# Moving the step widths' products to the entry's end, and four gate units to the head of the recurrence's outputs

## The chip, the core and the metric

The kernel runs as one program on one core of a Trainium2 chip. The metric is the time of one execution on the device in microseconds (us), median of several runs. A profiled execution gives the trace from which the rows below are taken. Its abbreviations: PE is TensorE's matrix multiplication and PEld its weight loads, DVE is VectorE, ACT is ScalarE, POOL is GpSimd, SP the engine that issues the transfers.

## The reference

Two network blocks in sequence, on 512 latent tokens of width 1024 and, in the first block, a context of 256 tokens. The change lies in the first block's mixer:

```python
def branch_inputs(t):
    z, xbc, dt_raw, q, f, v, g = _split(t @ w_in, IN_SIZES)
    xbc = jax.nn.silu(dwconv1d(xbc, conv_w, conv_b))
    ...
dt_l = jax.nn.softplus(lat['dt'][:, :, d] + dt_bias[d])     # step widths, 16 heads x 2 directions
yl_d, _ = ssd_scan(xs, dt_l, a_coef, bm, cm, s_ctx)         # state-space scan, both directions
lf_l, k_l = hgrn_gates(lat['f'][:, :, d], lb, first)        # log_sigmoid(f), sigmoid(-f)
ol_d, _ = gla_scan(q, k_l, v, lf_l, st_ctx)                 # gated linear recurrence, both directions
...
ys = rms_norm(y * jax.nn.silu(z), ssd_nw, SSD_GROUPS)
os_ = rms_norm(o, hg_nw, HG_HEADS) * jax.nn.silu(g)
return jnp.concatenate([ys, os_], -1) @ w_out
```

So `dt_raw` (32 columns) and the two gates `z` and `g` (1024 columns each) are all products of the same input with slices of `w_in`; they may be made wherever there is time, as long as the scan has the step widths and the merge has the gates.

## The kernel before, in words

Products are made in three passes of high and low parts (`three_passes`, lines 249 to 251: high x high, low x high, high x low), so one product of a 128-row piece is three matmuls. The program is a sequence of stages; a stage ends when all its engines have ended. Within a stage each engine runs its own list of instructions in order, and semaphores (`wait_ge`, `then_inc`) tie the lists together. Nothing is scheduled by the hardware or a compiler: the order is what the code writes, plus, in the recurrence's outputs, a small plan.

**The entry** (`entry`, line 1716 on). TensorE multiplies twelve tiles of the columns `xbc`, each for the latent and (ten tiles) the context tokens, and in between sums slabs of the modulation weights (`ada.sums`, L1657). ScalarE evicts each tile (L1900, L1901), VectorE convolves it with four shifted additions (L1938), ScalarE applies Silu (L1860). At the end TensorE turns the rows of modulation sums into columns (`turn(riders, 2)`, L1666) and VectorE adds biases (L1682, L1684). Tile `t` uses PSUM bank `t % 4`; `lat_free` counts evicted tiles. `dt_w` is cast to high and low parts here too, but not multiplied.

**The scan's preparation** (`ssd_prepare`, line 1972). A short load of constants (L3612) separates it from the entry. TensorE multiplies `dt_w` by the inputs, 24 matmuls of 512 columns and 24 of 256; ScalarE copies the sums (`dt_rows`, L2036); TensorE turns them by tokens (L2012), while it also turns `xbc` (L2000); VectorE and ScalarE make softplus and the decays, with Exp and Ln tables (L2040, L2042).

**The recurrence's outputs** (`gla_outputs`, `GatesInOutputs`). Four chunks of 128 tokens; two groups `g` of four heads, nine steps `s` each, written alternately, so 72 steps `i` in a fixed order. In step 0 of a chunk ScalarE makes the sigmoids of a group (`gf`, `gk`, L2869, L2870) and VectorE the first operands (`gkk`, `gq`, L2978, L2980). In steps 1 to 7 VectorE updates `gk` and `gq` by running products of the gates (`gt`), which GpSimd makes level by level (L2923); TensorE multiplies small blocks (L3021, L3032), VectorE merges them; ScalarE weaves (`gw`, L2879) and places the results; step 8 closes the chunk.

Beside that the stage multiplies the gates: 16 slabs of 128 columns, `z` first and then `g`, each eight *units* of three matmuls with 512 columns. Units 0 to 27 are made in the stage before, 28 to 127 here. Half a slab of weights (four units) is loaded (`gate_ring`), cast on ScalarE (`gate_w_high`, L2597), its low part made on VectorE (`gate_w_low`, L2602); a finished slab is evicted with Silu on ScalarE (`evict`, L2612), and the slabs of `z` up to 7 are then multiplied into `y` on GpSimd (`gate_y`, L2617), which is written into the same list as its running products. The plan is a list `until`: how many units are done after step `i`, by the weights in `share`. From it follow the step at which each half is cast (`high_at`), its low part made one step later, the step of each eviction (`evict_at`), and the place of `gate_y`:

```python
self.until = [first + (end - first) * sum(weights[:i + 1]) // sum(weights) for i in range(len(order))]
self.high_at = {h: max(1, finished(stream.per_half * (h - stream.slots + 1)) + 1) for h in self.halves}
self.evict_at = {s: finished(DT * (s + 1)) + 1 for s in range(*self.ends["evicted"])}
while self.multiplied < DT and self.evict_at[self.multiplied] + 2 <= wanted_at:
    self.gate_y(pool, self.multiplied)
```

Of the kernel before, what the change touches and what calls it, by code (L numbers as in the profile page):

```python
# [8 lines left out]
F32 = mybir.dt.float32  # L9
F32R = mybir.dt.float32r  # L10
U32 = mybir.dt.uint32
ALU = mybir.AluOpType
# [5 lines left out]
DT = D // P  # L18
# [11 lines left out]
SSD_HEADS = 16  # L30
# [1595 lines left out]
SPANS = [(0, SEQ), (SEQ, CTX)]  # L1626
XS_T, B_T, C_T = 0, SSD_IN // P, SSD_IN // P + SSD_G
XBC_T = SSD_XBC // P
# [87 lines left out]
def entry(core, w_in, w_dt, h, x, rows, xbc, dt_in, dt_w, ada):  # L1716
# [14 lines left out]
             "steps_high", "cleared", "lit", "bordered", "used", "rows_taken", "turned", "shifted", "formed", "shaped", "fed_high", "fed", "w_high", "w_low",  # L1731
             "lat_done", "ctx_done", "lat_padded", "ctx_padded", "lat_free", "ctx_free", "lat_tapped", "ctx_tapped", "active"]
    with core.room(ctx_in=[P, DT, CTX], xbc_pad=[P, pads, LAT_PAD + CTX_PAD], xbc_ring=[P, 2, DT, P], ada_rows=[P, ADA_W],
# [3 lines left out]
         steps_high, cleared, lit, bordered, used, rows_taken, turned, shifted, formed, shaped, fed_high, fed, w_high, w_low, lat_done, ctx_done, lat_padded,  # L1737
         ctx_padded, lat_free, ctx_free, lat_tapped, ctx_tapped, active) = sems
        piece_in, slab_in, x_in = [piece_in0, piece_in1, piece_in2], [slab_in0, slab_in1], [x_in0, x_in1]
        mods, ring, banks = ada.mods, ada.ring, core.banks  # L1740
# [57 lines left out]
        def _(pe):  # L1798
            def slab(s, first, last):
                for part in range(2):  # L1800
                    n = 2 * s + part
                    pe.wait_ge(piece_in[n % 3], 16 * (n // 3 + 1))
                    ada.sums(pe, sums_bank, n % 3, part, s - first, s == first and part == 0, s == last and part == 1).then_inc(used, 1)

            def turn(count, times):
                pe.wait_ge(rows_taken, times)
                ada.turn(pe, turned_bank, ada_rows, count).then_inc(turned, 1)
# [19 lines left out]
            for t in range(1, XBC_T):  # L1827
                if t >= 2:
                    pe.wait_ge(w_low, t + 1)
                    if t >= 4:  # L1830
                        pe.wait_ge(lat_free, t - 3)
                    for k in range(DT):
                        product(t, k, 0)
                    if t < C_T:
                        pe.wait_ge(ctx_free, t - 1)
                        for k in range(DT):
                            product(t, k, 1)
                for s in behind.get(t, []):
                    slab(EARLY + s, EARLY, LATE - 1)
            turn(riders, 2)  # L1840

# [72 lines left out]
        def _(dve):  # L1914
# [41 lines left out]
            for t in range(XBC_T):  # L1956
                convolve(t)
                if t + 2 < XBC_T:
                    take_low(t + 2)
                if t == 0:  # L1960
                    dve.wait_ge(steps_high, 1)
                    dve.tensor_tensor(dt_w[1][:], dt_in[:], dt_w[0][:].bitcast(F32), ALU.subtract)
            dve.wait_ge(turned, 2)
# [8 lines left out]
def ssd_prepare(core, h, dt_w, rows, xbc, x_tok, b_tok, dt, a, left, faded, grown):  # L1972
# [11 lines left out]
    with core.room(dt_rows=[heads, TOK], a_exp=[P, heads], soft=[P, tiles, heads]) as (by_head, a_exp, soft), \  # L1984
            core.stage("made", "rows_taken", "steps_turned", "biased", "folded", "exp_done", "soft_done", "dt_done", "a_exp_done",
                       "a_done", "summed", "left_done", "exp_left", "turned", "taken") as (
                block, made, rows_taken, steps_turned, biased, folded, exp_done, soft_done, dt_done, a_exp_done, a_done, summed,
                left_done, exp_left, turned, taken):
# [5 lines left out]
        def _(pe):  # L1994
# [7 lines left out]

            for n, (start, size) in enumerate(SPANS):
                for k in range(DT):
                    mm = three_passes(pe, banks[n][0:heads, 0:size], [part[:, k, :] for part in dt_w],
                                      [part[:, k, 0:size] for part in h[n]], k == 0, k == DT - 1)
                mm.then_inc(made, 1)
            for n in range(ahead):
# [18 lines left out]
        def _(act):  # L2027
# [6 lines left out]
            for n, (start, size) in enumerate(SPANS):  # L2034
                act.wait_ge(made, n + 1)
                act.activation(by_head[:, start:start + size], banks[n][0:heads, 0:size], ACT.Copy).then_inc(rows_taken, 1)  # L2036
# [613 lines left out]
class GatesInOutputs(GatePart):  # L2650
# [5 lines left out]
    share = ((4, 4, 4, 4, 2, 2, 2, 0, 0), (4, 4, 4, 4, 2, 2, 2, 0, 4))  # L2656
    per_chunk = 18
    early = 2 * CHUNK
# [7 lines left out]
    def plan(self, order, o_bank, o_taken, o, sems):  # L2666
# [5 lines left out]
        weights = [self.share[g][s] for _, g, s in order]  # L2672
        self.until = [first + (end - first) * sum(weights[:i + 1]) // sum(weights) for i in range(len(order))]
        last = len(order) - 1
# [15 lines left out]
    def pe(self, pe, i):  # L2690
# [10 lines left out]
        if i in self.spread_at:  # L2701
# [9 lines left out]
            mm.then_inc(self.y_spread, 1)  # L2711
        self.units(pe, self.until[i - 1] if i else self.first_unit, self.until[i])

# [76 lines left out]
def gla_outputs(core, q, f, v, o, first, second, stream):  # L2790
# [24 lines left out]
    with core.room(**pair("gw", [P, HALF_HEADS, CHUNK]), **pair("gt", [P, tots]),  # L2815
# [184 lines left out]
        def _(pe):  # L3000
# [23 lines left out]
            def large(c, g, m):  # L3024
# [9 lines left out]
                mm.then_inc(levelled[g], 1)  # L3034

            for i, (c, g, s) in enumerate(order):
                if s == 0:
# [1416 lines left out]
```

## Time and profile before

| | us |
|---|---|
| median of 3 runs | 2775.19 (2770.65 to 2778.4) |
| profiled execution | 2776.33 |
| its span, first to last instruction | 2774.5 |
| entry's last activation to preparation's first | 171.26 to 175.53 |
| outputs: ScalarE's first to last instruction | 637.40 to 821.73 |

The span is what the trace shows; 1.8 us lie around it. In the timelines a row is an instruction, or several alike in a row merged (x8), with its start from the span's beginning, its length, and in brackets how long the engine stood idle before and what ended that. Matmuls overlap, so their rate is read from the distance of starts and not from their length.

### The profile page before, as it was taken

To read this page: it belongs to the slowest core of one execution; us is meant where nothing else is said; L and a number is where in the kernel's file an instruction comes from. 1 tells how busy PE (TensorE), PEld (TensorE's weight loads), DVE (VectorE), ACT (ScalarE), POOL (GpSimd) and SP (SyncE) were. 2 spreads that over 40 slices of the span, in tenths; PEclk is the share of its full clock that TensorE was granted. 3 is DMA by queue.
4 is the path that set the end of the run, shared out by engine and by line. 5 is a ranking of instruction groups with operands and counts; after the bars stand their busy time and mean duration, and the time that the engine had idled before them with its cause. 6 is when DMAs were issued, how large, how long until landed. Compare 5 with 4: busy or idle time off the path is not lost. (4 is left out here: it accounts for less than half of the span.)

```text
span 2774.5 us, 42105 instructions
## 1 busy us (share of the span) xinstructions
PE 2608.0 (94%) x16298; PEld 2036.5 (73%) x16298; DVE 1656.4 (60%) x2629; ACT 1093.6 (39%) x1817; POOL 168.7 (6%) x170
## 2 busy tenths in 40 slices
PE   6978999988889999999998999999899998999998
PEld 3753698876668788887664788878588766888887
DVE  3536512267766588844898798853763776544432
ACT  3441211145563465422534555522321254355521
POOL 0015400012223000000000000000000000000000
PEclk8999999999999999999999999999999998999999
DMA  8734322211114133241110233341431000333232
GB/s 310 247 115 141 133 54 61 68 35 38 44 43 137 54 106 91 83 136 47 49 58 27 72 106 98 91 117 50 135 85 46 3 17 28 89 97 98 83 112 70
DMA packets 382087, 240.99 MB, mean 87 GB/s; under 512 B 7792, under 2 KB 353776, under 8 KB 381936
## 3 DMA queue, kind: packets, MB, share of 16 engines
q1 hardware_dynamic: 381936, 238.89, 28.4%
q8 instruction: 106, 1.74, 0.3%
q14 instruction: 45, 0.37, 0.0%
HBM read 236.24 MB, written 2.10 MB: 86 GB/s over the span
## 5 line engine op out<-in xcount | busy, mean ns | idle before, releaser
L1252 DVE SCALAR_TENSOR_TENSOR ffn_acc<-ffn_pad,cols_sb,ffn_acc 128x512 f32<-128x512 f32 x380 | 263.7, 746 | 32.1 <-ACT ffn_acc L1179 32.1
L249 PE MATMUL bank<-ffn_x_high,pre_high 128*128 128x512 f32 x528 | 207.4, 393 | 4.9 <-DVE ffn_x_low L523 3.5
L251 PE MATMUL bank<-ffn_x_high,pre_low 128*128 128x512 f32 x528 | 205.6, 389 | 0.0
L250 PE MATMUL bank<-ffn_x_low,pre_high 128*128 128x512 f32 x528 | 205.6, 389 | 0.0
L249 PE MATMUL bank<-ffn_x_high,ffn_w_high 128*128 128x512 f32 x528 | 205.5, 389 | 0.0
L250 PE MATMUL bank<-ffn_x_low,ffn_w_high 128*128 128x512 f32 x528 | 205.4, 389 | 0.0
L251 PE MATMUL bank<-ffn_x_high,ffn_w_low 128*128 128x512 f32 x528 | 205.4, 389 | 0.0
L249 PE MATMUL bank<-ffn_h_high,ffn_down_w_high 128*128 128x512 f32 (+1 forms) x546 | 199.6, 366 | 0.5 <-DVE ffn_h_low L1047 0.5
L251 PE MATMUL bank<-ffn_h_high,ffn_down_w_low 128*128 128x512 f32 (+1 forms) x546 | 198.5, 364 | 0.0
L250 PE MATMUL bank<-ffn_h_low,ffn_down_w_high 128*128 128x512 f32 (+1 forms) x546 | 198.5, 363 | 0.0
L812 ACT ACTIVATE ffn_down_w_high<-ffn_down_ring 128x1408 fp32r<-128x1408 f32 (+1 forms) x45 | 60.5, 1344 | 204.9 <-PE bank L251 185.0
L877 DVE TENSOR_TENSOR ffn_down_w_low<-ffn_down_ring,ffn_down_w_high 128x1408 fp32r<-128x1408 f32 (+1 forms) x45 | 71.1, 1581 | 102.4 <-ACT ffn_down_w_high L812 102.4
L1214 DVE TENSOR_TENSOR pre_low<-pre_ring,pre_high 128x1024 fp32r<-128x1024 f32 x60 | 73.3, 1222 | 90.8 <-ACT pre_high L1151 90.1
L1477 DVE SCALAR_TENSOR_TENSOR conf_u<-conf_pad,cols_sb,conf_u 128x512 f32<-128x512 f32 x156 | 117.2, 752 | 11.2 <-ACT conf_u L1443 5.5
L249 PEld LDWEIGHTS bank<-ffn_x_high,pre_high 128*128 128x128 f32 x528 | 99.1, 188 | 32.6 <-DVE ffn_x_low L523 12.1
L249 PEld LDWEIGHTS bank<-ffn_h_high,ffn_down_w_high 128*128 128x128 f32 x546 | 103.0, 189 | 17.6 <-DVE ffn_h_low L1047 0.9
L250 PEld LDWEIGHTS bank<-ffn_h_low,ffn_down_w_high 128*128 128x128 f32 x546 | 103.0, 189 | 16.7 <-issue 0.5
L251 PEld LDWEIGHTS bank<-ffn_h_high,ffn_down_w_low 128*128 128x128 f32 x546 | 103.0, 189 | 16.1
L249 PEld LDWEIGHTS bank<-ffn_x_high,ffn_w_high 128*128 128x128 f32 x528 | 99.1, 188 | 20.9 <-DVE ffn_w_low L1214 0.4
L251 PEld LDWEIGHTS bank<-ffn_x_high,pre_low 128*128 128x128 f32 x528 | 99.1, 188 | 20.7
L251 PEld LDWEIGHTS bank<-ffn_x_high,ffn_w_low 128*128 128x128 f32 x528 | 99.1, 188 | 20.6
L250 PEld LDWEIGHTS bank<-ffn_x_low,ffn_w_high 128*128 128x128 f32 x528 | 99.1, 188 | 20.5
(744 smaller groups left out, 6246.3 us busy)
## 6 DMA issues: line engine op xcount, KB each, us to landing
ada_ring<-in_ada_w SPq DMA_DIRECT2D x48, 1024.0 KB, 6.9
pre_ring<-in_ffn_w_up SPq DMA_DIRECT2D x88, 512.0 KB, 3.7
pre_ring<-in_ffn_w_in SPq DMA_DIRECT2D x44, 512.0 KB, 3.7
ffn_down_ring<-in_ffn_w_down SPq DMA_DIRECT2D x28, 704.0 KB, 4.5
pj_ring<-in_w_in SPq DMA_DIRECT2D x24, 512.0 KB, 3.7
ffn_down_ring<-in_ffn_w_out SPq DMA_DIRECT2D x14, 704.0 KB, 4.2
pre_ring<-in_conf_w SPq DMA_DIRECT2D x18, 512.0 KB, 4.8
gate_ring<-in_mix_w_in SPq DMA_DIRECT2D x32, 256.0 KB, 2.8
```

The costliest lines, as they stand in the source:

```text
L249: pe.matmul(bank, weights[0], acts[0], start=start, stop=False)
L250: pe.matmul(bank, weights[0], acts[1], start=False, stop=False)
L251: return pe.matmul(bank, weights[1], acts[0], start=False, stop=stop)
L812: act.activation(high[n % slots][:, 0:k1 - k0], ring[:, n % 2, 0:k1 - k0], ACT.Copy).then_inc(piece_high, 1)
L877: dve.tensor_tensor(low[n % slots][:, 0:k1 - k0], ring[:, n % 2, 0:k1 - k0], high[n % slots][:, 0:k1 - k0].bitcast(F32), ALU.subtract).the ...
L1214: dve.tensor_tensor(slot(u)[1], ring[:, u % 2], slot(u)[0].bitcast(F32), ALU.subtract).then_inc(low_done, 1)
L1252: dve.scalar_tensor_tensor(out=dst, in0=src, scalar=conv_w(2 * i + j, n), in1=dst, op0=ALU.mult, op1=ALU.add).then_inc(tapped[j], 1)
L1477: dve.scalar_tensor_tensor(out=conv[:, j, :], in0=pad[:, j % pads, n:n + SEQ], scalar=core.col("conf_dw_w", j, n), in1=conv[:, j, :], op0= ...
```

## The change

In the entry, TensorE makes the step widths' products after the last `xbc` tile and before it turns the modulation rows; it waits for the low part of `dt_w` (a new semaphore `steps_split`) and for the two banks it writes to be free. They are gone from the preparation, and with them the wait of ScalarE's copies. In the outputs, TensorE multiplies four units ahead of step 0 (`pe_begin`), and the plan spreads 96 units instead of 100 over the steps, counted from those four.

```diff
--- entry, TensorE
                 for s in behind.get(t, []):
                     slab(EARLY + s, EARLY, LATE - 1)
+            pe.wait_ge(steps_split, 1)
+            for n, (start, size) in enumerate(SPANS):
+                pe.wait_ge(lat_free, XBC_T - 3 + n)
+                for k in range(DT):
+                    three_passes(pe, banks[n][0:2 * SSD_HEADS, 0:size], [part[:, k, :] for part in dt_w],
+                                 [part[:, k, 0:size] for part in h[n]], k == 0, k == DT - 1)
             turn(riders, 2)
--- entry, VectorE
-                    dve.tensor_tensor(dt_w[1][:], dt_in[:], dt_w[0][:].bitcast(F32), ALU.subtract)
+                    dve.tensor_tensor(dt_w[1][:], dt_in[:], dt_w[0][:].bitcast(F32), ALU.subtract).then_inc(steps_split, 1)
--- ssd_prepare, TensorE
-            for n, (start, size) in enumerate(SPANS):
-                for k in range(DT):
-                    mm = three_passes(pe, banks[n][0:heads, 0:size], [part[:, k, :] for part in dt_w],
-                                      [part[:, k, 0:size] for part in h[n]], k == 0, k == DT - 1)
-                mm.then_inc(made, 1)
--- ssd_prepare, ScalarE
-                act.wait_ge(made, n + 1)
--- GatesInOutputs
-    per_chunk = 18
+    per_chunk, lead = 18, 4
-        self.until = [first + (end - first) * sum(weights[:i + 1]) // sum(weights) for i in range(len(order))]
+        begun = first + self.lead
+        self.until = [begun + (end - begun) * sum(weights[:i + 1]) // sum(weights) for i in range(len(order))]
-        self.units(pe, self.until[i - 1] if i else self.first_unit, self.until[i])
+        self.units(pe, self.until[i - 1] if i else self.first_unit + self.lead, self.until[i])
+
+    def pe_begin(self, pe):
+        self.units(pe, self.first_unit, self.first_unit + self.lead)
--- gla_outputs, TensorE
+            gates.pe_begin(pe)
             for i, (c, g, s) in enumerate(order):
```

What this does to the order. On TensorE at the end of the entry, before (`xbc_w` belongs to the last tile, `dt_w` to the step widths, `ada_rows` to the turn, `xbc` and `dt_rows` to the preparation's transposes; the branches part the stages):

```order
L251 MATMUL bank<-h_high,xbc_w_low 128x512
L1666 MATMUL bank<-const_sb,ada_rows 128x12x2 x4
L229 UNCONDITIONAL_BRANCH
L1993 UNCONDITIONAL_BRANCH
L249 MATMUL bank<-h_high,dt_w_high 32x512
...
L251 MATMUL bank<-h_ctx_high,dt_w_low 32x256
L2000 MATMUL bank<-const_sb,xbc 128x128 x12
L2012 MATMUL bank<-const_sb,dt_rows 128x32 x6
```

and now:

```order
L251 MATMUL bank<-h_high,xbc_w_low 128x512
L249 MATMUL bank<-h_high,dt_w_high 32x512
...
L251 MATMUL bank<-h_ctx_high,dt_w_low 32x256
L1666 MATMUL bank<-const_sb,ada_rows 128x12x2 x4
L229 UNCONDITIONAL_BRANCH
L1999 UNCONDITIONAL_BRANCH
L2006 MATMUL bank<-const_sb,xbc 128x128 x12
L2013 MATMUL bank<-const_sb,dt_rows 128x32 x6
```

The 48 products moved across the stage's border, in front of the turn.

On ScalarE at the head of the third chunk of the outputs, before (from the first group's weave to the second group's first weave and beyond; the first `gf`, `gk` below are the second group's):

```order
L2879 ACTIVATE gw_27<-gk_5292 128x512
L2855 ACTIVATE o_hg<-bank 128x4x128
L2597 ACTIVATE gate_w_high<-gate_ring 128x512
L2869 ACTIVATE gf_5291<-f 128x512
L2870 ACTIVATE gk_5293<-f 128x512
...
L2879 ACTIVATE gw_27<-gk_5293 128x512
...
L2597 ACTIVATE gate_w_high<-gate_ring 128x512
L2612 ACT_TABLE_LOAD
L2612 ACTIVATE o_gates<-bank 128x512
```

and now:

```order
L2883 ACTIVATE gw_27<-gk_5293 128x512
L2859 ACTIVATE o_hg<-bank 128x4x128
L2597 ACTIVATE gate_w_high<-gate_ring 128x512
L2612 ACT_TABLE_LOAD
L2612 ACTIVATE o_gates<-bank 128x512
L2873 ACT_TABLE_LOAD
L2873 ACTIVATE gf_5292<-f 128x512
L2874 ACTIVATE gk_5294<-f 128x512
...
L2883 ACTIVATE gw_27<-gk_5294 128x512
```

The eviction stands between the two groups' sigmoids with a table load on either side. The heads of the second and fourth chunk have the same change (slabs 6 and 12, here 9).

On GpSimd in the first chunk of the outputs, before (`gt` are the running products, smaller with each level; `x_sb` is `y` multiplied by a gate):

```order
L2923 TENSOR_TENSOR gt_27<-gf_5291 128x512
L2617 TENSOR_TENSOR x_sb<-x_sb,gate_sb 128x512 x2
L2923 TENSOR_TENSOR gt_27<-gt_27 128x256 x2
L2617 TENSOR_TENSOR x_sb<-x_sb,gate_sb 128x512
L2923 TENSOR_TENSOR gt_27<-gt_27 128x128 x2
L2923 TENSOR_TENSOR gt_27<-gt_27 128x64 x2
L2923 TENSOR_TENSOR gt_27<-gt_27 128x32 x2
L2617 TENSOR_TENSOR x_sb<-x_sb,gate_sb 128x512
L2923 TENSOR_TENSOR gt_27<-gt_27 128x16 x2
```

and now:

```order
L2927 TENSOR_TENSOR gt_27<-gf_5292 128x512
L2617 TENSOR_TENSOR x_sb<-x_sb,gate_sb 128x512 x3
L2927 TENSOR_TENSOR gt_27<-gt_27 128x256 x2
L2927 TENSOR_TENSOR gt_27<-gt_27 128x128 x2
L2617 TENSOR_TENSOR x_sb<-x_sb,gate_sb 128x512
L2927 TENSOR_TENSOR gt_27<-gt_27 128x64 x2
L2927 TENSOR_TENSOR gt_27<-gt_27 128x32 x2
L2927 TENSOR_TENSOR gt_27<-gt_27 128x16 x2
```

Slab 4's multiplication moved in front of the 256-wide level, slab 5's in front of the 64-wide one. In the second chunk slab 7's moved from behind the 256-wide level to in front of it.

## Rows read from the trace of the kernel before

**Rows 1.** The profile page, part 1: busy time, share of the span and instructions by engine.

```profile
PE 2608.0 (94%) x16298; PEld 2036.5 (73%) x16298; DVE 1656.4 (60%) x2629; ACT 1093.6 (39%) x1817; POOL 168.7 (6%) x170
```

**Rows 2.** TensorE timeline, entry's end: start us, us, line, operation, xcount, [idle before, releaser].

```profile
165.69 0.39 PE L251 MATMUL bank<-h_high,xbc_w_low 128*128 128x512 f32 x1
168.44 1.90 PE L1666 MATMUL bank<-const_sb,ada_rows 128*128 128x24 f32 x8 [2.36 <-ACT ada_rows L1846]
175.56 0.60 PE L249 MATMUL bank<-h_high,dt_w_high 128*32 128x512 f32 x1 [5.22 <-PEq L227]
...
178.10 0.48 PE L249 MATMUL bank<-h_high,dt_w_high 128*32 128x512 f32 x1
...
182.33 0.28 PE L249 MATMUL bank<-h_ctx_high,dt_w_high 128*32 128x256 f32 x1
...
185.09 1.47 PE L2000 MATMUL bank<-const_sb,xbc 128*128 128x128 f32 x12
```

**Rows 3.** One stretch: PE, PEld, DVE, ACT, POOL busy (xcount), granted clock, DMA share, GB/s.

```profile
175.50:178.10 2.60, 2.54 (x7) 1.03 (x7) 0.00 (x0) 1.51 (x2) 0.00 (x0) 0.50 0.00 0
```

**Rows 4.** Timeline of ScalarE from the entry's end into the preparation.

```profile
170.54 0.72 ACT L1860 ACTIVATE xbc<-xbc,cols_sb 128x512 f32<-128x512 f32 x1 [2.16 <-DVE xbc L1938]
175.53 1.28 ACT L2033 ACT_TABLE_LOAD   x1 [4.26 <-PEq L227]
...
182.53 0.59 ACT L2036 ACTIVATE dt_rows<-bank 32x512 f32<-32x512 f32 x1 [5.48 <-PE bank L251]
185.29 0.37 ACT L2036 ACTIVATE dt_rows<-bank 32x256 f32<-32x256 f32 x1 [2.17 <-PE bank L251]
...
187.87 0.36 ACT L2040 ACTIVATE soft<-soft 128x192 f32<-128x192 f32 x1 [0.57 <-DVE soft L2058]
```

**Rows 5.** Timeline of VectorE in the recurrence's outputs, the rows with an idle time that matters.

```profile
660.68 0.77 DVE L2950 TENSOR_TENSOR gk<-gk,gt 128x512 f32<-128x512 f32 x1 [1.64 <-POOL gt L2923]
...
671.66 0.42 DVE L2950 TENSOR_TENSOR gk<-gk,gt 128x256 f32<-128x256 f32 x1 [1.45 <-POOL gt L2923]
...
685.62 0.69 DVE L2978 TENSOR_TENSOR gkk<-gk 128x512 f32<-128x512 f32 x1 [2.17 <-ACT gk L2870]
...
694.76 1.41 DVE L2950 TENSOR_TENSOR gk<-gk,gt 128x512 f32<-128x512 f32 x1 [2.27 <-POOL gt L2923]
...
705.10 0.77 DVE L2950 TENSOR_TENSOR gk<-gk,gt 128x512 f32<-128x512 f32 x1 [1.65 <-POOL gt L2923]
...
729.43 0.69 DVE L2978 TENSOR_TENSOR gkk<-gk 128x512 f32<-128x512 f32 x1 [1.32 <-ACT gk L2870]
...
782.31 0.69 DVE L2978 TENSOR_TENSOR gkk<-gk 128x512 f32<-128x512 f32 x1 [0.78 <-ACT gk L2870]
```

**Rows 6.** Two stretches of the outputs, columns as in group 3.

```profile
738.30:768.20 29.90, 29.76 (x452) 24.28 (x445) 17.67 (x35) 18.44 (x45) 0.00 (x0) 1.00 0.16 40
782.30:815.20 32.90, 28.98 (x514) 20.97 (x514) 32.68 (x59) 19.77 (x40) 7.91 (x11) 0.95 0.19 51
```

**Rows 7.** Line L1666's instructions, late form: ns min/median/max, first and last start us.

```profile
L1666 PE MATMUL bank<-const_sb,ada_late x8: 182/262/263, 322.2 to 322.9; 128*128 128x16 f32 x8
```

**Rows 8.** Timeline of VectorE at the entry's end.

```profile
170.83 0.16 DVE L1682 SCALAR_TENSOR_TENSOR mods<-bank,cols_sb 128x16 f32<-128x16 f32 x1
```

**Rows 9.** Timeline of TensorE at the head of the recurrence's outputs.

```profile
640.37 0.66 PE L3021 MATMUL bank<-o_hg,gkk 128*32 128x32 f32 x32 [4.95 <-DVE gkk L2978]
```

**Rows 10.** Timeline of GpSimd in the first chunk of the outputs.

```profile
658.81 1.38 POOL L2617 TENSOR_TENSOR x_sb<-x_sb,gate_sb 128x512 f32<-128x512 f32 x1 [5.92 <-ACT gate_sb L2612]
```

**Rows 11.** Timeline of ScalarE in the second chunk of the outputs.

```profile
683.40 0.62 ACT L2869 ACTIVATE gf<-f 128x512 f32<-128x512 f32 x1
...
689.29 0.62 ACT L2597 ACTIVATE gate_w_high<-gate_ring 128x512 fp32r<-128x512 f32 x1
689.93 1.28 ACT L2612 ACT_TABLE_LOAD   x1
691.22 0.60 ACT L2612 ACTIVATE gate_sb<-bank 128x512 f32<-128x512 f32 x1
```

More of the change, by code:

```diff
@@ L1731, in entry @@
              "steps_high", "cleared", "lit", "bordered", "used", "rows_taken", "turned", "shifted", "formed", "shaped", "fed_high", "fed", "w_high", "w_low",
-             "lat_done", "ctx_done", "lat_padded", "ctx_padded", "lat_free", "ctx_free", "lat_tapped", "ctx_tapped", "active"]
+             "lat_done", "ctx_done", "lat_padded", "ctx_padded", "lat_free", "ctx_free", "lat_tapped", "ctx_tapped", "active", "steps_split"]
     with core.room(ctx_in=[P, DT, CTX], xbc_pad=[P, pads, LAT_PAD + CTX_PAD], xbc_ring=[P, 2, DT, P], ada_rows=[P, ADA_W],
@@ L1737, in entry @@
          steps_high, cleared, lit, bordered, used, rows_taken, turned, shifted, formed, shaped, fed_high, fed, w_high, w_low, lat_done, ctx_done, lat_padded,
-         ctx_padded, lat_free, ctx_free, lat_tapped, ctx_tapped, active) = sems
+         ctx_padded, lat_free, ctx_free, lat_tapped, ctx_tapped, active, steps_split) = sems
         piece_in, slab_in, x_in = [piece_in0, piece_in1, piece_in2], [slab_in0, slab_in1], [x_in0, x_in1]
@@ L1984, in ssd_prepare @@
     with core.room(dt_rows=[heads, TOK], a_exp=[P, heads], soft=[P, tiles, heads]) as (by_head, a_exp, soft), \
-            core.stage("made", "rows_taken", "steps_turned", "biased", "folded", "exp_done", "soft_done", "dt_done", "a_exp_done",
+            core.stage("rows_taken", "steps_turned", "biased", "folded", "exp_done", "soft_done", "dt_done", "a_exp_done",
                        "a_done", "summed", "left_done", "exp_left", "turned", "taken") as (
-                block, made, rows_taken, steps_turned, biased, folded, exp_done, soft_done, dt_done, a_exp_done, a_done, summed,
+                block, rows_taken, steps_turned, biased, folded, exp_done, soft_done, dt_done, a_exp_done, a_done, summed,
                 left_done, exp_left, turned, taken):
```

## The prediction, made before the changed kernel was run

> **What bounds the kernel now.** I read the page's busy times first: TensorE is busy for 2608.0 of 2774.5 us [rows 1], so over the whole program only work taken off TensorE's idle places can pay, and what counts is where the two changed places wait. Then I read the timelines of both places, engine by engine, and asked at each idle time who ended it.
>
> At the entry's end TensorE issues its last product at 165.69, waits 2.36 us for ScalarE's copy, turns eight small rows until 170.34 and is then idle for 5.22 us until the preparation begins at 175.56 [rows 2]. The preparation's first 2.60 us run at a granted clock of 0.50, the 1.2 GHz level [rows 3]: the products of the step widths start there after that pause. What follows is a chain: products, ScalarE's two copies, transposes, VectorE, ScalarE's exponential at 187.87 [rows 4].
>
> In the recurrence's outputs TensorE isn't the bound in three of the four chunks. VectorE steps through them and waits in two kinds of places [rows 5]: four times for GpSimd's running products (gt), and at the head of the second, third and fourth chunk for ScalarE's sigmoids of the second head group (gk). Only in the third chunk, where the squares are counted, is TensorE itself full: 29.76 us busy of 29.90 [rows 6].
>
> **The entry's part.** 24 products of 512 columns and 24 of 256 move in front of the turn of the modulation rows. At the 2.4 GHz level 18 of the wide ones take 182.33 - 178.10 = 4.23 us, 0.235 each [rows 2], so 24 take 5.64; the narrow ones take 185.09 - 182.33 = 2.76. They follow the last product without a pause, so I price all at the fast level: 165.92 + 8.40 = 174.32. That is past ScalarE's copy and past the convolution, so only a part of them is hidden: ScalarE's last activation, which ends the entry today, is over at 171.26 [rows 4].
>
> The turn comes after them. It took 1.90 us before [rows 2]; the eight of the late turn, after a busy TensorE, start within 0.7 us of each other and last 0.26 [rows 7], so 0.96. I take 0.96, because TensorE comes from full work here too, and keep 1.90 as the other end. VectorE's biases ended at 170.99 [rows 8], 0.65 after the turn. The entry then ends at 174.32 + 0.96 + 0.65 = 175.93, which is 4.67 later than before, and with the same 4.27 us between the stages (171.26 to 175.53) the preparation starts at 180.20.
>
> There ScalarE finds its sums ready. Table load 1.28 plus the small exponential and the two copies, for which I take 1.1 from the copies' 0.59 and 0.37 [rows 4], give 182.6 in place of 185.66. TensorE's first twelve transposes, 1.47 us before, stand ahead of those of the step widths and now follow a pause like the one that ended at 175.56, so I double them: 183.1. The exponential came 2.78 us after the start of those transposes; now 180.20 + 2.78 + 1.47 + 0.5 for the six small ones at the slow level = 184.9. Gain: 187.87 - 184.9 = 3.0 us. If the turn stays at 1.90 it is 2.0, if more transposes run slow 1.0; if none does, 3.5 at most. I take -3.0. No DMA moves; the load of constants between the stages is inside the 4.27.
>
> **The outputs' part.** Three matmuls a unit, four units: twelve matmuls at the head, 12 x 0.43 = 5.1 us if all at the slow level (the first wide products of the preparation start 0.42 apart, 175.56 to 178.10 with six of them). TensorE was idle for 4.95 us there [rows 9], but part of that lies before the stage begins, so its first small products come up to 2 us late. VectorE, which is busy with the second group's products then, has no need of them earlier. Taken at 0, between -1 and +1.
>
> What the four units cost elsewhere comes by the plan. Everything that hangs on finished units (casting a slab, evicting it with Silu, GpSimd's multiplication by it) is placed one or two steps sooner, at its new place in each engine's queue. Three such moves matter.
>
> (a) GpSimd. The multiplication by slab 6's gate no longer holds the second chunk's products up, and the one of slab 5 no longer the first chunk's last ones. VectorE's four waits, 1.64 + 1.45 + 2.27 + 1.65 = 7.0 us [rows 5], go in their present places. But slab 4's now stands ahead of the second level of products in the first chunk, slab 5's ahead of the fourth, and slab 7's ahead of the second level in the second chunk. GpSimd waits in such a place until ScalarE has evicted (5.92 us in the row for slab 4) [rows 10], and all products queue behind. A new wait of VectorE in three places, each priced as the mean of the four old ones, 1.75: +5.3.
>
> (b) ScalarE. Evictions 6, 9 and 12 move from behind the second group's sigmoids to between the two groups' in the second, third and fourth chunk. Silu and sigmoid need different tables, so each move puts load, eviction, load in front of four sigmoids: 1.28 + 0.60 + 1.28 and the gaps, the row of one switch being 689.93 to 691.22 [rows 11], = 3.2 us. In the fourth chunk a cast of 0.52 moves ahead of them too: 3.7. VectorE already waits for exactly these sigmoids (2.17, 1.32, 0.78 us idle, all released by ScalarE's gk) [rows 5], so nothing is there to hide them. Behind VectorE's first operation on them queue all of its updates of both groups, and TensorE's small products wait for those. In the fourth chunk VectorE is busy 32.68 of 32.90 us afterwards [rows 6]; in the third TensorE is full: neither gives anything back. +3.2, +3.2, +3.7 = +10.1. The removed loads (one a chunk, later, beside VectorE's work) and the ones that come instead I count as even, up to +0.6 the other way.
>
> The Trainium skill ("ScalarE: Activation LUTs", section "What ACT_TABLE_LOAD costs") gives a switch 1.283 us of load and 1.38 of drain, 2.66 together. The trace has the load between a cast that ends at 689.91 and an eviction at 691.22 and shows no drain; by the page each move would cost 5.9 and the sum would be 8.3 higher.
>
> (c) The last step multiplies two units instead of three, behind the last attention products: -0.70 (three matmuls of 0.235).
>
> Sum: -3.0 + 0 - 7.0 + 5.3 + 10.1 - 0.7 = +4.7. The profiled execution took 2776.33 us, 1.14 over the median of 2775.19; it gives 2781.0, and on the median, which I predict, 2779.9. About 0.3%, 8.3 us, is what can be told from no change, so this is "no change".
>
> **Rivals.**
> Slower: GpSimd's queue becomes the bound of the first two chunks. With slab 4's and slab 7's gates ahead of the second level, VectorE's wait holds ScalarE's eviction and GpSimd's wait in one circle. For it: 5.92 us of wait at GpSimd, of which 1.64 reached VectorE only since that level was already done. Against: the evictions come sooner by a step or two. If each of the three waits is 3.3 (twice 1.64) the outputs gain +4.6, and if the entry gives only 1.0, another +2.0: 2779.9 + 6.6 = 2786.5. It decides once two of the three waits exceed 3 us.
> A little faster: the new places cost VectorE nothing, since GpSimd gets through its products between evictions: -5.3, and -0.5 at the entry: 2774.1.
> Faster: the sigmoids of the second group have slack that the rows don't show, so that (b) is free as well and the old waits go: -7.0 - 0.7 - 3.0 = -10.7, 2764.5. Against it are the three rows with gk as the releaser.
> The drain of the page: an eviction pair at 5.9 us: 2779.9 + 8.3 = 2788.2. Against: the gap of 1.29 in the row.
>
> **How the numbers follow.** Forecast 0.56, with its own range 2775 to 2784; GpSimd the bound 0.20; a little faster 0.14; faster 0.06; drain 0.04. Slower by over 8.3 us (above 2783.5): most of 0.20, all of 0.04 and the edge of the forecast: 0.24. Faster (below 2766.9): 0.05. Within: 0.71. The range that leaves out the far half of the slower cases and the faster one is 2771 to 2786.5; the runs of before lie 2770.65 to 2778.4, so some of that is scatter.
>
> **What will show it.** Entry: the step widths' products directly behind 165.69 at 0.23 us spacing, preparation starting near 180.2, exponential near 185. Outputs, counted from the stage's start: VectorE's gk waits 3 us longer in the second to fourth chunk, six table loads beside them; no wait of VectorE for gt before the first chunk's last level, where 1.45 stood, but new ones at the second level of the first and second chunk. Wrong if the gk waits don't grow, if the waits for gt sum to much less than 5 or more than 10 us, or if the preparation starts after 182.

## The result and the profile after

The changed kernel takes 2796.11 us, median of 4 runs (2793.49 to 2798.91), against 2776.80 for the kernel before, 4 runs on the same chip: 1.0071 times as long, 95% interval 1.0056 to 1.0086. The forecast was 2779.9 and "no change"; it is 19 us slower. The profiled spans differ by 17.3 us (2791.8 and 2774.5). The page's row on TensorE, which answers to [rows 1], has the same work at 11.6 us more:

```profile
PE 2619.6 (94%) x16298; PEld 2046.3 (73%) x16298; DVE 1657.5 (59%) x2629; ACT 1101.2 (39%) x1823; POOL 167.4 (6%) x170
```

**The entry went as forecast.** TensorE's timeline, for [rows 2]; columns as there:

```profile
174.41 0.96 PE L1666 MATMUL bank<-const_sb,ada_rows 128*128 128x24 f32 x8
...
180.39 2.79 PE L2006 MATMUL bank<-const_sb,xbc 128*128 128x128 f32 x12 [5.01 <-PEq L227]
```

The turn lasts 0.96, the preparation begins at 180.35 (forecast 180.20), and its twelve transposes take 2.79 where they took 1.47, as forecast. ScalarE there, for [rows 4]:

```profile
184.78 0.36 ACT L2040 ACTIVATE soft<-soft 128x192 f32<-128x192 f32 x1 [0.73 <-DVE soft L2058]
```

The exponential starts at 184.78 in place of 187.87: 3.1 us gained, forecast 3.0. ScalarE's first instruction of the scan, the next stage, comes 3.1 earlier too (195.75, 198.83 before).

**The outputs went wrong.** They took 185.36 us before and 209.00 after: 23.6 more, where the forecast's terms for the outputs sum to 7.7 (all but the entry's -3.0). Here is each chunk as a window, from its first sigmoid to the next chunk's, columns as in [rows 3] (length, PE, PEld, DVE, ACT, POOL busy, granted clock, DMA). The kernel before:

```profile
637.40:679.40 42.00, 33.70 (x605) 25.13 (x606) 31.56 (x56) 26.36 (x53) 14.83 (x16) 0.92 0.20 52
679.40:723.22 43.82, 37.46 (x629) 28.16 (x628) 30.66 (x61) 26.61 (x54) 11.40 (x14) 0.96 0.15 38
723.22:776.63 53.41, 47.86 (x739) 39.49 (x738) 34.20 (x69) 35.76 (x72) 9.88 (x12) 1.00 0.15 37
776.63:822.76 46.13, 38.24 (x629) 28.62 (x629) 35.73 (x63) 27.17 (x54) 9.45 (x12) 0.96 0.13 36
```

And the changed kernel:

```profile
634.11:679.64 45.53, 37.29 (x617) 28.04 (x618) 32.38 (x57) 26.66 (x53) 14.11 (x16) 0.93 0.20 54
679.64:725.97 46.33, 37.00 (x626) 28.10 (x625) 30.49 (x61) 29.50 (x56) 11.42 (x14) 0.93 0.14 36
725.97:792.26 66.29, 57.44 (x733) 47.43 (x732) 33.38 (x67) 38.08 (x74) 9.42 (x12) 0.82 0.10 25
792.26:843.11 50.85, 38.18 (x626) 28.46 (x625) 36.57 (x64) 29.55 (x56) 9.42 (x12) 0.93 0.12 33
```

The chunks grew by 3.5, 2.5, 12.9 and 4.7 us. Read the clock beside the length: in the third chunk it fell from 1.00 to 0.82, and TensorE's busy time rose by 9.6 us for work that is the same but for a few units. VectorE's waits there, which answer to [rows 5]:

```profile
657.01 0.98 DVE L2954 TENSOR_TENSOR gk<-gk,gt 128x512 f32<-128x512 f32 x1 [1.85 <-POOL gt L2927]
...
665.93 0.69 DVE L2954 TENSOR_TENSOR gk<-gk,gt 128x512 f32<-128x512 f32 x1 [1.52 <-POOL gt L2927]
...
689.18 0.69 DVE L2982 TENSOR_TENSOR gkk<-gk 128x512 f32<-128x512 f32 x1 [5.49 <-ACT gk L2874]
...
704.82 0.99 DVE L2954 TENSOR_TENSOR gk<-gk,gt 128x512 f32<-128x512 f32 x1 [3.24 <-POOL gt L2927]
...
735.52 0.69 DVE L2982 TENSOR_TENSOR gkk<-gk 128x512 f32<-128x512 f32 x1 [4.65 <-ACT gk L2874]
...
801.78 0.69 DVE L2982 TENSOR_TENSOR gkk<-gk 128x512 f32<-128x512 f32 x1 [4.63 <-ACT gk L2874]
```

Its waits for the sigmoids (gk) at the heads of chunks 2 to 4 are 5.49, 4.65 and 4.63 in place of 2.17, 1.32 and 0.78, together 10.5 longer: term (b), forecast 10.1. ScalarE in the second chunk shows the reason; [rows 11] is the same eviction before, behind the sigmoids:

```profile
683.75 1.28 ACT L2612 ACT_TABLE_LOAD   x1
685.05 0.60 ACT L2612 ACTIVATE gate_sb<-bank 128x512 f32<-128x512 f32 x1
685.66 1.28 ACT L2873 ACT_TABLE_LOAD   x1
686.96 0.63 ACT L2873 ACTIVATE gf<-f 128x512 f32<-128x512 f32 x1
```

Load 1.28, eviction 0.60, load 1.28 and the next sigmoid. VectorE's waits for GpSimd (gt) are 1.85, 1.52 and 3.24, together 6.6: term (a), forecast 5.3 against the old 7.0.

What the forecast hadn't in it is on TensorE. In the first chunk, where [rows 9] shows the head before, in the changed kernel:

```profile
639.07 0.54 PE L3025 MATMUL bank<-gq,gw 128*32 128x32 f32 x32 [1.52 <-DVE gq L2984]
...
643.18 0.80 PE L249 MATMUL bank<-h_high,gate_w_high 128*128 128x512 f32 x1 [3.57 <-ACT gate_sb L2612]
...
646.04 0.66 PE L3025 MATMUL bank<-o_hg,gkk 128*32 128x32 f32 x32
```

The first step's unit is the first of slab 4 and needs the bank of slab 2, so it waits 3.57 us for ScalarE's eviction of slab 2 (gate_sb). Behind it in TensorE's queue stand the second group's first levels, which begin at 646.04, 11.93 us after the stage's first sigmoid (634.11). In the kernel before they began 8.40 us after it (637.40), with no such wait:

```profile
645.80 0.48 PE L3021 MATMUL bank<-o_hg,gkk 128*32 128x32 f32 x32
```

ScalarE's side in the changed kernel:

```profile
641.24 1.28 ACT L2612 ACT_TABLE_LOAD   x1
642.53 1.09 ACT L2612 ACTIVATE gate_sb<-bank 128x512 f32<-128x512 f32 x2
...
649.86 0.63 ACT L2597 ACTIVATE gate_w_high<-gate_ring 128x512 fp32r<-128x512 f32 x1 [5.67 <-PE bank L251]
```

The eviction comes at 642.53, behind all eight sigmoids and a table load. ScalarE, queued on a weight copy for slots that TensorE's products free, then waits 5.67 us for them. The granted clock is no difference here: from 642 to 646 it was 0.51 in the kernel before and is 0.57 here. The third chunk differs in it. There [rows 6] showed a full TensorE at clock 1.00; after, one window of it:

```profile
768.50:782.50 14.00, 14.00 (x78) 12.03 (x79) 2.19 (x5) 8.60 (x27) 0.00 (x0) 0.51 0.08 19
```

TensorE is busy 14.00 us of 14.00 and runs at 0.51.

After the outputs the changed kernel is 20.4 us late, at the end 17.3. Between, 4.5 us are regained in code that is the same in both: 209.35 us at granted clock 0.96 before (from 1941.76), 204.86 at 0.98 after (from 1961.70), with the same 941 matmuls. Such stretches differ from profile to profile: from 1813 to 2346 the kernel before took 533.0 us, the twelve other profiles of this study 526.9 to 532.7 for the same work. A few us of whole time are therefore not told apart by one profile; what follows goes by the windows of the outputs.

### The profile page after: what moved, and what is told of

It reads as the page before. It is cut to its first block and busy times, and to the rows that moved or that the text cites. A ratio compares the mean times of both kernels' runs of the same rounds, so it can differ in the third digit from the quotient of the medians.

```text
span 2791.8 us, 42112 instructions
## 1 busy us (share of the span) xinstructions
PE 2619.6 (94%) x16298; PEld 2046.3 (73%) x16298; DVE 1657.5 (59%) x2629; ACT 1101.2 (39%) x1823; POOL 167.4 (6%) x170
## 5 line engine op out<-in xcount | busy, mean ns | idle before, releaser
L249 PEld LDWEIGHTS bank<-ffn_h_high,ffn_down_w_high 128*128 128x128 f32 x546 | 103.0, 189 | 17.3 <-DVE ffn_h_low L1047 0.5
L251 PEld LDWEIGHTS bank<-ffn_x_high,ffn_w_low 128*128 128x128 f32 x528 | 99.1, 188 | 20.4
```

The lines of the kernel that those rows point to most:

```text
L249: pe.matmul(bank, weights[0], acts[0], start=start, stop=False)
L251: return pe.matmul(bank, weights[1], acts[0], start=False, stop=stop)
```

## The experiments

The theory formed from the two traces: beside the sigmoids' 10.5 us, the excess is TensorE's clock, which falls behind waits that the new plan makes. The rivals: the order of work on ScalarE makes the third chunk long, and the clock is only a mark of it; or the earlier start of the stage shifts the slow stretches.

### entry_alone

```diff
-    per_chunk, lead = 18, 4
+    per_chunk, lead = 18, 0
```

> The step widths' products at the entry's end, and the outputs as they were before the change (no units at their head). The theory now held (the whole loss sits in the outputs' new order): 3 us faster than before, about 2773.7, with the outputs' stage at 185.4 us as before. Rival (the earlier start alone puts TensorE's slow stretches elsewhere, and part of the 23.6 us by which the outputs grew comes from that): the outputs' stage is longer than 190 us here, and the time is 2778 or more.

Measured: median 2770.05, ratio to the kernel before 0.9980 (0.9963 to 0.9996). The outputs:

```profile
636.32:821.91 185.59, 157.38 (x2596) 121.50 (x2597) 132.25 (x246) 116.02 (x230) 45.58 (x54) 0.96 0.16 40
```

185.59 us: the earlier start alone does nothing to them.

### head_alone

The changed kernel's outputs with the old entry and preparation.

```diff
-    per_chunk = 18
+    per_chunk, lead = 18, 4
...
+            gates.pe_begin(pe)
             for i, (c, g, s) in enumerate(order):
```

> The four units at the head of the outputs with the plan that follows from them, and the step widths' products where they were before. Theory now held: outputs' stage near 209 us as in the changed kernel, against 185.4, so 20 to 24 us slower than before, about 2799. Rival (the shift by 3 us has a part in it): outputs' stage under 200 us, about 2785 to 2790.

Measured: 2795.82, ratio 1.0071 (1.0048 to 1.0095). The outputs:

```profile
641.78:850.92 209.14, 170.19 (x2596) 131.90 (x2597) 132.91 (x246) 124.00 (x236) 44.42 (x54) 0.89 0.14 36
```

209.14 us though they start 7.7 us later than in the changed kernel. The loss is the outputs' plan, and the shift has no part in it.

### evictions_behind

```diff
+        self.evict_at = {s: at + (at > 1 and at % self.per_chunk == 0 and at <= last) for s, at in self.evict_at.items()}
```

> The changed kernel, with the evictions of slabs 6, 9 and 12 one step later, so that they stand behind the second group's sigmoids and not between the two groups'. Slow-clock theory (the wait between the sigmoids leaves TensorE idle, its clock falls, and the third chunk's other 9.5 us are that): the 10.4 us between the sigmoids go and most of the 9.5 us of the third chunk with them, 17 to 20 us, about 2777 to 2779. Rival (the third chunk's other 9.5 us come from the order of the later evictions and weight copies on ScalarE, and the slow clock there is only their mark): the 10.4 us go and no more, about 2786. Recorded forecast's sizes: minus 10.1, 2786.

Measured: 2776.42, ratio 1.0008 (0.9994 to 1.0021), 19.7 below the changed kernel. Its four chunks:

```profile
635.42:680.97 45.55, 37.28 (x617) 28.06 (x618) 32.40 (x57) 26.70 (x54) 14.13 (x16) 0.93 0.20 54
680.97:721.48 40.51, 34.92 (x626) 26.63 (x625) 31.69 (x61) 26.66 (x54) 12.55 (x14) 1.00 0.17 41
721.48:776.38 54.90, 48.59 (x733) 40.22 (x732) 33.35 (x67) 35.10 (x71) 9.43 (x12) 0.97 0.12 31
776.38:822.77 46.39, 36.04 (x626) 27.00 (x626) 36.34 (x64) 26.93 (x53) 9.43 (x12) 1.00 0.13 36
```

The third chunk falls by 11.4, of which 3.3 lie between the sigmoids; the second, at 40.51, is now 3.3 shorter than before the change, since its waits for gt there, 2.27 and 1.65 us before, are down to one of 0.6. The first keeps its 45.5. The fourth, at 46.39, gets back 4.5 of the 4.7 by which it had grown.

### filled

```diff
+                if s == 0 and c and g:
+                    pe.wait_ge(att_taken[g], 6 * c)
+                    fill(pe, core, level_bank(g, 0), 5)
                 if s == 0:
                     small(c, g, 0)
```

> The changed kernel, with five products of a constant (128x512, 0.593 us each at full clock, 3.0 us) on TensorE in each of chunks 2, 3 and 4, where it waits for the second group's sigmoids; their output is overwritten. They shorten no wait of another engine. Slow-clock theory: TensorE's clock stays at its upper level in chunk 3, and the time falls by 5 to 9.5 us, to 2787 to 2791. Rival (order of work on ScalarE): no gain, 0 to 2 us slower, 2796 to 2798, even where the clock comes out higher.

Measured: 2785.93, ratio 1.0036 (1.0014 to 1.0058), 10 us below the changed kernel; but the ten times lie between 2782.03 and 2801.36, three of them above 2795. The products stand at the heads of the second, third and fourth chunk. TensorE's row of them in the third:

```profile
732.49 4.45 PE L257 MATMUL bank<-const_sb 128*128 128x512 f32 x10
```

The third chunk:

```profile
725.57:784.91 59.34, 53.08 (x746) 42.28 (x745) 33.69 (x68) 37.87 (x74) 9.43 (x12) 0.97 0.11 28
```

Each of the five useless products is two matmuls in the trace, so that they take 4.45 us and not the 3.0 expected. They bring 6.95 us in this chunk, with the evictions where they were and the wait for gk as long (20.7 us in all eight, 20.3 in the changed kernel). The clock is 0.97 in place of 0.82, and TensorE's busy time is 4.4 us shorter although 4.45 of it are new. So of the 9.6 us that the wait doesn't account for, 6.95 are the clock and not the order on ScalarE; the other 2.6 stay unexplained here. Since the second chunk has such products too, filled doesn't say which of them act on the third.

### ninth_behind

```diff
+        self.evict_at[9] += 1
```

> The changed kernel with eviction 9 alone moved behind the second group's sigmoids of chunk 3. Slow-clock theory: chunk 3 goes from 66.3 us to 55 as in evictions_behind (of these 11.4 only 3.3 lie between the sigmoids), the others stay at 45.5, 46.3 and about 51; time 11 us below the changed kernel, about 2785. Rival (the clock in chunk 3 depends on what chunks 1 and 2 did, through the distance to TensorE's earlier work): chunk 3 gets back the 3.3 us only, about 2793.

Measured: 2788.41, ratio 1.0056 (1.0037 to 1.0075). The third chunk:

```profile
727.80:782.65 54.85, 48.55 (x733) 40.21 (x732) 33.33 (x67) 35.05 (x71) 9.43 (x12) 0.97 0.12 31
```

One eviction moved by one place gives the chunk 11.4 us back, as the theory had it; the others stay at 44.3, 45.6 and 51.2. In whole time less of it is seen: 13.7 us above the kernel before (2774.74 in these runs), 5.6 better than the changed kernel's 19.3, where 11 were expected.

### first_steps_at_head

```diff
-        self.until = [begun + (end - begun) * sum(weights[:i + 1]) // sum(weights) for i in range(len(order))]
+        self.until = [max(begun, first + (end - first) * sum(weights[:i + 1]) // sum(weights)) for i in range(len(order))]
```

> The changed kernel, but the four units at the head are those of the first two steps, and every later step keeps the units it had before the change, so that evictions and weight copies stand where they stood before (but for eviction 3 and weight copy 10, one step earlier). The head's own worth is what is measured. Theory: with no unit waiting for slab 2's bank in the first step, the first chunk takes 42 us as before the change, up to 2 us less or more, the other chunks 43.8, 53.4 and 46.1, and the time is that of the step widths' products alone, about 2770 to 2772. Rival (filling TensorE ahead of the first step costs by itself, by a wait of ScalarE for weights that TensorE frees late): first chunk 45 us, time 2774 or more.

Measured: 2778.39, ratio 1.0024 (1.0012 to 1.0037). First and third chunk:

```profile
636.32:680.79 44.47, 35.36 (x605) 26.38 (x606) 32.17 (x56) 26.22 (x53) 14.75 (x16) 0.88 0.19 49
...
724.67:778.11 53.44, 47.88 (x739) 39.48 (x738) 34.22 (x69) 35.77 (x72) 9.87 (x12) 1.00 0.15 36
```

The rival's size, 44.47: without units in the first two steps TensorE is idle there, and its clock is low afterwards (0.88 in the chunk). The head by itself costs 2.4 us against entry_alone's 42.07, not nothing.

### head_filled

first_steps_at_head, with two constant products in each of three idle places of the first chunk.

```diff
                     small(c, g, 0)
+                    if c == 0:
+                        fill(pe, core, o_bank[0], 2)
                     small(c, g, 1)
...
+                    if i == 2:
+                        fill(pe, core, o_bank[0], 2)
                     small(c, g, s + 1)
```

> As first_steps_at_head, with three pairs of constant products (1.2 us a pair) on TensorE in the idle times behind the head's units, where its clock fell to half in the first chunk (646.5 to 654.8 us). Slow-clock theory: the clock stays up, the first chunk takes 42 us instead of 44.5, time 2.5 us below first_steps_at_head, in the first chunk at least. Rival (the units moved to the head leave the first levels with a longer chain of their own, not a slower clock): first chunk 44.5 us or more.

Measured: 2778.02, ratio 1.0014 (1.0005 to 1.0023). First and third chunk:

```profile
635.52:678.34 42.82, 38.95 (x617) 27.11 (x618) 32.06 (x56) 26.30 (x52) 14.76 (x16) 0.96 0.19 51
...
721.42:783.68 62.26, 56.83 (x738) 47.42 (x737) 34.08 (x69) 36.06 (x72) 9.88 (x12) 0.84 0.13 31
```

The first chunk does as the slow-clock theory says (42.82): 1.65 of the 2.4 us come back. But the third, untouched and 53.44 in first_steps_at_head, takes 62.26 here at clock 0.84. By these two profiles, what the first chunk does is felt in the third. The medians don't show it: they differ by 0.4 us where the two chunks together would make 7, so whether the third chunk is long in every execution stays open.

### behind_and_free and behind_and_free_again

evictions_behind with the first step's two units in the second step.

```diff
+        self.until[0] = begun
```

> As evictions_behind (evictions 6, 9, 12 behind the second group's sigmoids), and the first step's two units, which waited for the eviction of slab 2, stand in the second step, behind the second group's first two levels. Theory: the wait of 3.6 us on TensorE no longer holds those levels up nor lets the clock fall; first chunk 42 us instead of 45.5, time 3 to 4 us below evictions_behind, about 2772 to 2773. Rival (the first chunk's extra 3.5 us come from the weight copies 9 to 11 on ScalarE, which now stand ahead of its copies for the levels): first chunk stays at 45 us or more, time 2776.

Measured: 2779.46, ratio 1.0012 (0.9998 to 1.0026), no gain. The first and third chunk:

```profile
636.40:679.92 43.52, 36.26 (x617) 27.53 (x618) 32.28 (x57) 26.66 (x54) 14.11 (x16) 0.96 0.22 56
...
720.42:782.46 62.04, 56.34 (x736) 46.94 (x735) 33.70 (x68) 35.39 (x72) 9.43 (x12) 0.83 0.11 27
```

The first is better by 2.0, with 0.58 us left of the wait of 3.57, the second with 40.50 as in evictions_behind, and the third 62.04 against 54.90, with the same instructions in the same order. Here is the third chunk in two windows in evictions_behind:

```profile
721.48:754.86 33.38, 29.20 (x547) 22.70 (x545) 26.03 (x46) 22.00 (x38) 9.43 (x12) 1.00 0.17 42
754.86:776.38 21.52, 19.39 (x196) 17.52 (x187) 7.32 (x21) 13.10 (x33) 0.00 (x0) 0.92 0.06 14
```

And in this kernel:

```profile
720.42:753.80 33.38, 29.20 (x547) 22.71 (x545) 26.03 (x46) 21.98 (x38) 9.43 (x12) 1.00 0.17 42
753.80:782.46 28.66, 27.14 (x199) 24.23 (x190) 7.67 (x22) 13.41 (x34) 0.00 (x0) 0.64 0.05 10
```

The first 33.38 us are alike to 0.02. Then TensorE's rows part. In evictions_behind:

```profile
754.48 0.46 PE L3037 MATMUL bank<-gq,gk 128*32 128x32 f32 x32
754.87 1.05 PE L2700 MATMUL bank<-const_sb,gate_sb 128*128 128x1 f32 x8
...
755.78 0.48 PE L249 MATMUL bank<-h_high,gate_w_high 128*128 128x512 f32 x1
```

The same products here:

```profile
753.41 0.46 PE L3038 MATMUL bank<-gq,gk 128*32 128x32 f32 x32
753.80 1.22 PE L2701 MATMUL bank<-const_sb,gate_sb 128*128 128x1 f32 x8
...
754.89 0.78 PE L249 MATMUL bank<-h_high,gate_w_high 128*128 128x512 f32 x1
```

In the one the counts (128x1, eight of them) keep at 1.05 us and the next product at 0.48; in the other the clock falls inside the same group, the one that begins at 753.80, and from there TensorE's products take up to nearly twice as long. No engine had waited differently within the chunk, and TensorE had been busy for 19.82 of the 20 us up to 754.42. That is 7.1 us of the clock alone. The same kernel profiled again, for which was expected:

> The kernel of behind_and_free once more, for a second profile: its third chunk took 62.0 us with TensorE's clock low in the chunk's second half, evictions_behind 54.9 with the same instructions there. If the fall of the clock hangs on where in time the chunk falls, it may come out near 55 here; if it hangs on the program, 62 again. The other three chunks within 0.3 us of 43.5, 40.5 and 46.4.

```profile
722.47:784.49 62.02, 56.32 (x736) 46.93 (x735) 33.68 (x68) 35.38 (x71) 9.43 (x12) 0.83 0.11 27
```

62.02, started 2 us later: where in time the chunk falls doesn't decide. Two profiles of two have the fall; whether it comes in every execution, the kernel's twelve times (2770.16 to 2784.74) don't tell.

### third_filled

behind_and_free, with a constant product ahead of each of four steps of the third chunk.

```diff
+                if 44 <= i < 48:
+                    pe.wait_ge(o_taken[0], 2)
+                    fill(pe, core, o_bank[0], 1)
```

> As behind_and_free, with one constant product (0.59 us at full clock) ahead of each of four levels in the middle of chunk 3 (steps 44 to 47, just where TensorE's clock fell in that kernel), on a busy TensorE: 2.4 us of work more. Slow-clock theory: with wide products among the narrow ones the clock stays up there, and chunk 3 goes from 62.0 us to 55 plus 2.4, 57 to 58, faster by 4 to 5 us in spite of the added work. Rival (the chunk's second half is long for another reason and the clock only its mark, or wide products don't hold it): 62 us plus 2.4 or more, up to 67 at half clock.

Measured: 2776.88, ratio 1.0009 (0.9998 to 1.0021). The third chunk:

```profile
724.82:783.22 58.40, 52.30 (x744) 42.05 (x743) 33.69 (x68) 35.18 (x72) 9.42 (x12) 0.97 0.12 29
```

58.40 in place of 62.04. The work added to a full engine is eight matmuls, 3.4 us at the 4.45 for ten in filled and not the 2.4 expected: evictions_behind's 54.90 and 3.4 make 58.3, so the fall's whole 7.1 us are gone. The granted clock is 1.00 until 774.8. The fall had come in a stretch with many narrow products (32 columns, 1 column) among the wide ones, but evictions_behind has the same stretch without a fall, and an edit in the first chunk alone decided over it too. That it is the width of the added products that kept the clock up isn't shown.

### gates_later

The step widths' products alone, and GpSimd's multiplications later in its queue.

```diff
-    per_chunk, lead = 18, 4
+    per_chunk, lead = 18, 0
...
-        while self.multiplied < DT and self.evict_at[self.multiplied] + 2 <= wanted_at:
+        while self.multiplied < DT and self.evict_at[self.multiplied] + 6 <= wanted_at:
```

> The step widths' products alone (no units at the head), and GpSimd multiplies by gates 4 to 7 one or two of its products later, when their evictions have long been done, so that its products of the decays are no longer queued behind a wait for an eviction. Theory (VectorE's four waits for gt of 1.64, 1.45, 2.27 and 1.65 us are worth their length, as the forecast counted them): outputs 5 to 7 us shorter than 185.6, time 5 to 6 us below the step widths' products alone, some 11 below the kernel before. Rival (another engine is late next at these places): 0 to 2 us, and other waits appear there.

Measured: 2771.71, ratio 0.9987 (0.9977 to 0.9997). The first two chunks:

```profile
635.80:675.55 39.75, 33.52 (x605) 25.31 (x606) 33.41 (x56) 26.54 (x52) 19.41 (x16) 0.91 0.20 55
675.55:717.34 41.79, 36.00 (x629) 27.23 (x628) 33.56 (x61) 26.60 (x53) 13.91 (x14) 1.00 0.17 40
```

2.3 and 2.1 us below entry_alone (42.07 and 43.90); no wait for gt is left in its trace. Outputs 181.16, a gain of 4.4 where 7.0 us of waits went: some 0.6 of each microsecond, and less than the 5 to 7 expected. In whole times this version and entry_alone can't be told apart; both beat the kernel before.

## Why the prediction was wrong

- **Entry, -3.0**: right, 3.1 in the trace, by the steps given and not by luck.
- **(b), +10.1**: right, the waits grew by 10.5. The Trainium skill ("ScalarE: Activation LUTs", section "What ACT_TABLE_LOAD costs") has 2.66 us a switch, a drain included. The trace again shows a load of 1.28 and 1.30 from its start to the activation behind it, without a drain.
- **(a), -7.0 and +5.3**: new waits 6.6. The second chunk's was 3.24 instead of 1.75. What a wait taken away is worth isn't one number: about 0.6 of its length in gates_later, which would make -7.0 too much, and all of it in evictions_behind's second chunk (3.3 us of wait and of chunk, at a granted clock of 1.00 in place of 0.96).
- **Head of the outputs, "taken at 0, between -1 and +1"**: this step failed first. I asked whether VectorE needed TensorE's first small products and didn't ask what the first step's unit waits for. It is four units further on than before and so needs a bank whose eviction stands behind the sigmoids: 3.57 us on TensorE, with the second group's levels behind it. The first chunk grew by 3.5 where my terms give 0.4. behind_and_free, with most of the wait gone, gives 2.0 back. Even with the wait avoided the head costs 2.4 us (first_steps_at_head), of which 1.65 go when its idle places are filled (head_filled).
- **"In the third TensorE is full: neither gives anything back"**: this failed for most of the loss. It prices a wait in front of a full TensorE at its length, 3.2, with the clock unchanged. The chunk grew by 12.9: 3.3 of wait, and 9.6 by which the same products kept TensorE busy longer, at a granted clock of 0.82 in place of 1.00. That the clock makes a loss of this size is shown: filled gives back 6.95 with the wait kept, and 7.1 us part two kernels that run the same chunk.
- **The rival "GpSimd's queue becomes the bound"**: one of the three waits passed 3 us, not two; it doesn't decide.
- **The fourth chunk**: my terms give 3.0, it grew by 4.7, with the granted clock at 0.93 in place of 0.96; the 1.7 are not taken apart.

None of the cases I gave had a slower TensorE in it, so the range ended at 2786.5. The low level of its clock stood in [rows 3] and I used it at the entry, but not for the outputs.

Open: why the clock falls in the third chunk of one kernel and not of another with the same work there. It came in both profiles of behind_and_free, and in profiles of two kernels that differ only in the first chunk it came once and once not; an earlier start by itself doesn't bring it (entry_alone, head_alone). In the changed kernel one fall follows an idle stretch: TensorE has 0.46 us of work between 733.97 and 737.97 and a granted clock of 0.54 in the 2 us behind. The fall at 753.80 in behind_and_free came with the engine busy. The Trainium skill ("TensorE: Matmul & The Clock Gate", section "What's actually happening") has a clock gate that is set by how busy the engine has been of late. The first of these falls agrees; for the second the page's rule doesn't tell the kernel from the one where it did not come.

## What to carry to other kernels

When work moves ahead in one engine's order, list for each moved piece the buffer that it writes and who must free it; a unit moved four places ahead also asks for its bank four places earlier. Where TensorE fills a stage, price an added wait at its length and, as a case of its own, at the lower clock for what follows: here 3.3 and 12.9 us. Before believing a gain or loss of a few us in a stage, look at the granted clock of the same stage in both traces.

## What wasn't expected of the hardware

TensorE ran at its lower level (0.51 granted) through 14.00 us in which it was busy for 14.00, with products of 512, 128 and 64 columns and of one. In another kernel its clock fell to that level behind 20 us in which it had been busy for 19.82. Eight matmuls of a constant put into that stage came with a clock of 0.97 over the chunk in place of 0.83, and the chunk was 3.6 us shorter, their own 3.4 included; ten in an idle place shortened the same stage of the changed kernel by 6.95.
